# Four per-buffer dependency records become records of 512-column sub-blocks

### Which function is being tuned?

```python
def stick_breaking_core(q, k, v, q_pos, k_pos):
    z = jnp.einsum('bqhd,bkhd->bhqk', q.astype(jnp.float32), k.astype(jnp.float32)) * (DH_B ** -0.5)
    before = k_pos[None, :] < q_pos[:, None]
    log_beta = jax.nn.log_sigmoid(z)
    log_keep = jnp.where(before, log_beta - z, 0.0)
    log_keep_after = lax.cumsum(log_keep, axis=3, reverse=True) - log_keep
    a = jnp.where(before, jnp.exp(log_beta + log_keep_after), 0.0)
    return jnp.einsum('bhqk,bkhd->bqhd', a, v.astype(jnp.float32))

def stick_breaking_layer(x, norm_g, w_in, w_out, past_k=None, past_v=None):
    b, s, _ = x.shape
    h = rms_norm(x, norm_g)
    q, k, v, gate = jnp.split(h @ w_in, [D_B, 2 * D_B, 3 * D_B], axis=-1)
...
    return x + y, k, v
```

### What does the change do?

The slots of `qpad`, `kT`, `Vb` and `gT` become lists, one slot for each 512 columns (4 key tiles in `Vb`); a fifth in `kT` and `Vb` is for the sample's 16 new rows. A write names the sub-block that it fills, a read the one that it uses. The buffers, instructions and their order are the same.

```diff
-        QP = [P.slot("qpad%d" % s_) for s_ in range(2)]
+        QP = [[P.slot("qpad%d_%d" % (s_, b)) for b in range(4)] for s_ in range(2)]
...
-        KT = [P.slot("kT%d" % s_) for s_ in range(2)]
+        KT = [[P.slot("kT%d_%d" % (s_, b)) for b in range(5)] for s_ in range(2)]
...
-        VS = [P.slot("V%d" % s_) for s_ in range(2)]
+        VS = [[P.slot("V%d_%d" % (s_, b)) for b in range(5)] for s_ in range(2)]
...
-        GT = [P.slot("gT%d" % s_) for s_ in range(2)]
+        GT = [[P.slot("gT%d_%d" % (s_, b)) for b in range(4)] for s_ in range(2)]
...
-                tasks.append(lambda: P.dma("pool", Vs[:, 0:16, :], cvv[:, :, g * 128:(g + 1) * 128], writes=[VS[st_]]))
+                tasks.append(lambda: P.dma("pool", Vs[:, 0:16, :], cvv[:, :, g * 128:(g + 1) * 128], writes=VS[st_][0:4]))
...
-                                                      op=ALU.mult), reads=[PS[PJ], W32[IREC]], writes=[GT[st_]])
+                                                      op=ALU.mult), reads=[PS[PJ], W32[IREC]], writes=[GT[st_][t0 // 512]])
...
                 P.op("act", lambda e: e.activation(out=kTs[:, tk:tk + nt], in_=w32[IK][:, :nt], func=AF.Copy),
-                     reads=[W32[IK]], writes=[KT[st_]])
+                     reads=[W32[IK]], writes=[KT[st_][tk // 512]])
...
-                        op0=ALU.mult), reads=[PS[PJ]], writes=[QP[st_]])
+                        op0=ALU.mult), reads=[PS[PJ]], writes=[QP[st_][t0 // 512]])
...
                 P.op("dve", lambda e: e.tensor_copy(out=kTs[:, tk:tk + nt], in_=ps[PJ][:, :nt]),
-                     reads=[PS[PJ]], writes=[KT[st_]])
+                     reads=[PS[PJ]], writes=[KT[st_][tk // 512]])
...
                 P.op("pool", lambda e: e.tensor_copy(out=Vs[:p_, kt_:kt_ + n2, :], in_=sview[:, :, 128:256]),
-                     reads=[STG[si_]], writes=[VS[st_]])
+                     reads=[STG[si_]], writes=[VS[st_][kt_ // 4]])
...
                     P.op("pe", lambda e, h=h: e.matmul(
                         ps[ab][:pk, h * nqt:(h + 1) * nqt], kTs[:, kt * 128:kt * 128 + pk], qp[h][:, q0:q0 + nqt],
                         start=(h == 0), stop=False, skip_group_check=True),
-                        reads=[KT[st_], QP[st_]], writes=[PS[ab]])
+                        reads=[KT[st_][kt // 4], QP[st_][q0 // 512]], writes=[PS[ab]])
...
                 P.op("pe", lambda e: e.matmul(ps[ob][:, :n2], Vs[:pk, kt, :], w16[atb][:pk, :n2],
                                               start=st["first"], stop=st["last"]),
-                     reads=[VS[st_], W16[atb]], writes=[PS[ob]])
+                     reads=[VS[st_][kt // 4], W16[atb]], writes=[PS[ob]])
```

More of the change, by code:

```diff
@@ L291, in build_program @@
             for c in range(2):
-                P.op("pool", lambda e, s_=s_, c=c: e.memset(qpad[s_][c][:], 0.0), writes=[QP[s_]])
+                P.op("pool", lambda e, s_=s_, c=c: e.memset(qpad[s_][c][:], 0.0), writes=QP[s_])
         P.op("dve", lambda e: e.tensor_tensor(out=w32[0][:, 0:64], in0=lamv[:, 0, :], in1=lamv[:, 1, :], op=ALU.mult),
@@ L421, in cache_chunk @@
                     P.op("dve", lambda e: e.tensor_copy(out=kTs[:, c4 * 512:(c4 + 1) * 512], in_=ps[tb_][:, :]),
-                         reads=[PS[tb_]], writes=[KT[st_]])
+                         reads=[PS[tb_]], writes=[KT[st_][c4]])
                 for c4 in range(4):
@@ L465, in q0_c @@
                         in1=w32[ir][r0:r1, :nt], op0=ALU.mult, op1=ALU.mult),
-                        reads=[PS[PJ], SC, W32[ir]], writes=[QP[st_]])
+                        reads=[PS[PJ], SC, W32[ir]], writes=[QP[st_][t0 // 512]])
             def k0_c1(t0, nt, PJ, ir):
@@ L760, in s1 @@
                             ps[sbk][:pk, col:col + nq_], kTs[:, kt * 128:kt * 128 + pk], qp[c][:, qc],
-                            start=True, stop=(not diag)), reads=[KT[st_], QP[st_]], writes=[PS[sbk]])
+                            start=True, stop=(not diag)), reads=[KT[st_][kt // 4], QP[st_][q0 // 512]], writes=[PS[sbk]])
                         if diag:
@@ L793, in s3 @@
                             ps[ob][:, 0:2 * nq_], Vs[:pk, kt, :], w16[eb][:pk, m * 2 * nq_:(m + 1) * 2 * nq_],
-                            start=st["first"][m], stop=st["last"][m]), reads=[VS[st_], W16[eb]], writes=[PS[ob]])
+                            start=st["first"][m], stop=st["last"][m]), reads=[VS[st_][kt // 4], W16[eb]], writes=[PS[ob]])
                     sb_ = 4 + st["blk"]["par"]
@@ L805, in s3 @@
                         ps[ob][:, 0:2 * nq_], Vs[:pk, kt, :], w16[eb][:pk, m * 2 * nq_:(m + 1) * 2 * nq_],
-                        start=st["first"][m], stop=False), reads=[VS[st_], W16[eb]], writes=[PS[ob]])
+                        start=st["first"][m], stop=False), reads=[VS[st_][kt // 4], W16[eb]], writes=[PS[ob]])
                     P.op("pe", lambda e, m=m, ob=ob: e.matmul(
@@ L871, in p_og @@
                                                            in1=gTs[:, q0:q0 + nqt], op=ALU.mult),
-                         reads=[W32[e4], GT[st_]], writes=[W16[ot]])
+                         reads=[W32[e4], GT[st_][q0 // 512]], writes=[W16[ot]])
                 pq_add(par, 2, p_rs)
@@ L1001, in s6 @@
                             out=w16[ot][r0:r1, :nqt], in0=ps[ob][r0:r1, h * nqt:(h + 1) * nqt],
-                            in1=gTs[r0:r1, q0:q0 + nqt], op=ALU.mult), reads=[PS[ob], GT[st_]], writes=[W16[ot]])
+                            in1=gTs[r0:r1, q0:q0 + nqt], op=ALU.mult), reads=[PS[ob], GT[st_][q0 // 512]], writes=[W16[ot]])
                     queue_out_proj(widx, ot, st["blk"]["members"], 7, 3, tag)
```

### Where does the old version spend its time?

How to read it: one execution, slowest core, us unless ns; L and a number is a source line. 1 busy time by engine, 2 the same in 40 slices (tenths; PEclk the granted TensorE clock), 3 DMA queues, 4 the chain that set the end, 5 groups by cost and what they waited for, 6 DMA issues and landing times.

```text
span 6156.1 us, 89778 instructions; the slowest of 8 cores (6106.2 to 6156.1 us)
## 1 busy us (share of the span) xinstructions
PE 4238.2 (69%) x25384; PEld 2297.2 (37%) x25384; DVE 3383.5 (55%) x5772; ACT 3602.7 (59%) x6964; POOL 278.8 (5%) x464
## 2 busy tenths in 40 slices
PE   4777777766776777775577777775777777677456
PEld 2444444433332333332344444443333333233334
DVE  3444444444677766667344444443766667776434
ACT  3555555554677766667455555554766666776433
POOL 0000000000000000000000000000000000000010
PEclk9887777887999999998688888886999999999655
DMA  3110111111100111112111111110011110012576
GB/s 94 23 24 19 23 20 20 23 25 23 23 11 13 23 23 23 23 23 94 42 23 23 23 23 23 23 23 8 20 23 23 23 23 11 13 23 60 101 116 96
DMA packets 273079, 199.15 MB, mean 32 GB/s; under 512 B 43584, under 2 KB 257344, under 8 KB 272608
## 3 DMA queue, kind: packets, MB, share of 16 engines
q0 software_dynamic: 89856, 71.31, 8.6%
q1 hardware_dynamic: 182752, 122.11, 6.7%
HBM read 180.46 MB, written 84.21 MB: 43 GB/s over the span
## 4 chain that ended last, share of the span: by engine, by line
PE 48%; ACT 21%; DVE 14%; issue 13%; DMA 2%; POOL 1%; DVEq 1%; ACTq 0%; SPq 0%; POOLq 0%
PE ps L428 12%; ACT sb_w L780 5%; DVE sb_x_sb L650 5%; ACT sb_w L980 4%; PE ps L792 4%; PE ps L645 4%; PE ps L538 4%; ACT sb_w32all L934 4%; PE ps L919 3%; ACT sb_w L936 3%; PE ps L759 3%; PE ps L945 3%; DVE sb_w32all L963 3%; PE ps L796 3%; PE ps L374 2%
## 5 line engine op out<-in xcount | busy, mean ns | idle before, releaser
L650 DVE TENSOR_TENSOR sb_x_sb<-ps,sb_x_sb 128x512 f32<-128x512 f32 (+1 forms) x1056 | 720.5, 686 | 485.2 <-PE ps L645 445.1
L963 DVE TENSOR_TENSOR sb_w32all<-ps,sb_w32all 128x512 f32<-128x512 f32 (+1 forms) x1152 | 728.6, 632 | 187.2 <-PE ps L919 42.8
L936 ACT ACTIVATE sb_w<-sb_w32all 128x512 bf16<-128x512 f32 (+1 forms) x1288 | 756.6, 587 | 120.8 <-ACT sb_w32all L934 3.3
L428 PE MATMUL ps<-sb_hT,sb_wi 128*128 128x512 bf16 (+1 forms) x3456 | 792.5, 385 | 4.0 <-DVE sb_hT L383 4.0
L780 ACT ACTIVATE sb_w<-ps,sb_cf 128x512 bf16<-128x512 f32 (+2 forms) x1152 | 681.3, 615 | 188.3 <-PE ps L759 128.2
L934 ACT ACTIVATE sb_w32all<-ps 128x512 f32<-128x512 f32 (+1 forms) x1288 | 693.5, 538 | 157.6 <-PE ps L924 144.5
L980 ACT ACTIVATE sb_w<-sb_w32all 128x512 bf16<-128x512 f32 (+1 forms) x1288 | 734.8, 572 | 69.7 <-DVE sb_w32all L963 60.0
L645 PE MATMUL ps<-sb_wo,sb_w 128*128 128x512 bf16 (+1 forms) x1056 | 452.5, 451 | 447.1 <-DVE sb_x_sb L650 236.2
L945 PE MATMUL ps<-sb_w,sb_c 128*128 128x512 bf16 (+1 forms) x1288 | 485.2, 377 | 381.8 <-ACT sb_w L936 359.2
L919 PE MATMUL ps<-sb_qpad,sb_kT 128*128 128x256 bf16 (+2 forms) x2576 | 496.2, 275 | 277.0 <-DVE sb_w32all L963 206.9
L792 PE MATMUL ps<-sb_w,sb_Vb 128*128 128x256 bf16 (+2 forms) x2312 | 492.0, 288 | 235.5 <-ACT sb_w L780 177.8
(11 more groups left out here) (79 smaller groups left out, 4883.8 us busy)
## 6 DMA issues: line engine op xcount, KB each, us to landing
sb_wi<-win POOLq DMA_DIRECT2D x48, 1024.0 KB, 11.4
sb_x_sb<-xp SPq DMA_DIRECT2D x32, 512.0 KB, 19.5
v0p<-sb_stg SPq DMA_DIRECT2D x64, 256.0 KB, 2.6
k0p<-sb_stg SPq DMA_DIRECT2D x64, 256.0 KB, 2.4
k1p<-sb_stg SPq DMA_DIRECT2D x128, 128.0 KB, 1.9
v1p<-sb_stg SPq DMA_DIRECT2D x128, 128.0 KB, 1.9
yp<-sb_x_sb SPq DMA_DIRECT2D x32, 512.0 KB, 2.6
sb_stg<-ck SPq DMA_DIRECT2D x64, 256.0 KB, 6.9
```

The lines of the kernel that those rows point to most:

```text
L428: P.op("pe", lambda e, kc=kc: e.matmul(ps[PJ][:, :nt], wb[:, kc, col0:col0 + 128], hT[:, kc, t0:t0 + nt], start=(kc == 0), stop=(kc == 7)) ...
L650: P.op("dve", lambda e: e.tensor_tensor(out=x_sb[:nq, tq, half * 512:(half + 1) * 512], in0=ps[yb][:nq, :], in1=x_sb[:nq, tq, half * 512:( ...
L936: P.op("act", lambda e: e.activation(out=w16[spb][:pk, :n2], in_=w32[eb][:pk, :n2], func=AF.Ln, bias=1.0), reads=[W32[eb]], writes=[W16[spb]])
L963: P.op("dve", lambda e: e.tensor_tensor(out=w32[tb][:pk, :n2], in0=ps[ab][:pk, :n2], in1=w32[ra][:pk, :n2], op=ALU.add), reads=[PS[ab], W3 ...
```

### What were the times without the change?

| what | value |
|---|---|
| time, median of 2 runs (range) | 6118.54 us (6112.97 to 6124.1) |
| the profiled execution's own time | 6157.72 us |
| its span on the slowest core | 6156.1 us |
| TensorE matmul (PE) busy | 4238.2 us, 69% |
| VectorE (DVE) busy | 3383.5 us, 55% |
| ScalarE (ACT) busy | 3602.7 us, 59% |
| chain that ended last | PE 48%, ACT 21%, DVE 14%, issue 13% |

### What was predicted before the run?

VectorE's in-order tail was taken to limit each layer-1 prompt group's gain to about 2.4 us. Sixteen groups gain 38 us, so 6118.5 less 38 gives about 6080 us, range 6055 to 6112.

### Faster or slower?

Run time went down by 0.81%.

| | before | after |
|---|---|---|
| median of all executions (how many) | 6114.77 us (33) | 6101.05 us (34) |
| range | 6111.27 to 6294.66 us | 6055.22 to 6250.52 us |
| ratio | 1 | 0.9919, 95% interval 0.9897 to 0.9942 |
| profiled: cores 0 to 3 | 6106.2 to 6112.2 us, clock 0.862 to 0.865 | 6049.2 to 6058.7 us, clock 0.869 to 0.870 |

The change makes the kernel 0.81% faster: 6114.8 times 0.0081 is 50 us, by the interval 35 to 63 us. Read so, the full change took 6047.6 to 6054.8 us (47 dies).

A forecast was written before the change was run, and what follows sets the result against it.

The forecast's parts named there:

- the passage from projection to attention: Layer-1 prompt groups: first scores stop waiting for the last block's key copy, 51.1 us in 16 times; 38 us gained.
- Layer 0 and the sample: No gain: layer-0 transposes still wait for VectorE (63.3 us); the sample's first layer-1 key tile is written last.
- The rival: TensorE's list: 9 more waits for each of 48 groups at 0.28 us, 121 us, giving 6200 us; mostly expected covered.
- the gain of a group: Layer-1 prompt group start: VectorE's first attention copy stays behind the gate product, so about 2.4 us gained, not 3.2.
- the PSUM banks of the early work: Under VectorE's tail: first scores, both activations and two following matmuls can run in banks the tail has already left.

### Why was the prediction right, and where its sum was wrong?

The main cause. In the layer-1 prompt groups the first score matmuls no longer wait for the last block's q and k. Before, that wait was 51.1 us of idle TensorE in 16 times; with the full change it is gone, and with the slots of k and q alone split it is gone too and the 16 groups take 2517.4 to 2525.3 us on cores 0 to 3, as with the full change (2521.5 to 2524.6) and not the 2579.7 to 2583.3 of before. With V and the gate alone split the kernel took 1.0008 (0.9988 to 1.0028) of its old time.

- **Where and which way: right.** The forecast put the whole gain at the passage from projection to attention in layer 1 of the prompts. The traces have 59 us there, mean of four cores. Cores 0 to 3 were done 55.5 us earlier; the whole kernel, by its slowest core, gained 0.81% (0.58 to 1.03), 50 us, where 38 us were forecast.
- **Layer 0 and the sample: right.** They were forecast at nothing, and as means of four cores each moved by under 2 us (1.6 and 1.8 more). In layer 0 the transposes ahead of the scores wait for VectorE as before, 86.6 us on core 0 in both kernels.
- **The price of more waits on TensorE: right to discount, but not nothing.** The rival was 121 us, from nine more waits for each of 48 groups at 0.28 us. That 0.28 was idle time of the weight load while a matmul ran beside it (L949, 0.63 us from 1496.61 on), so it was no price of a wait. Layer 0 got the same finer slots and took 2184.7 to 2186.8 us, from 2182.6 to 2185.5. But with the slots of k and q alone split the kernel took 6038.1 to 6043.0 us (mean of a die's four cores, dies at their usual clock), and with all four split 6047.6 to 6054.8 (6049.8 to 6056.1 on the former's chip, with one VectorE instruction for each group left out): the slots of V and the gate, which gained nothing alone (1.0008), cost about 10 us on top. By which wait is not shown.
- **The step that failed: the gain of a group.** The forecast said that VectorE's list, whose first attention copy stands behind the projection's last work on VectorE (the tail), holds the gain to 2.4 us and not 3.2. The copy did move by 2.48 us, but it was not on the path. With the tail's last instruction left out the copy started 0.59 us earlier still, and the first attention weights on ScalarE didn't move (6.54 us after the gate's last exponential, 6.53 with the full change). ScalarE has three steps of exponential and logarithm to do ahead of those weights; its first step starts 3.36 us earlier, and all of that reaches the weights.
- **A term that was missing: the clock.** The forecast said nothing of it. Behind the wait TensorE ran at half clock for most of the stretch read (0.56 of full speed), and the third scores came late. With the wait filled by matmuls of no use, and nothing else changed, that went and the third exponential came 0.84 us earlier; the 16 groups gained 12 us.
- **A smaller miss in the same step.** The forecast had the PSUM banks of the early work free. One was not: by the code the second matmul behind the first logarithm (L949) writes the bank that the last block's q copy (L501) still reads. With the full change its weight load sat idle 0.38 us, and on cores 2 and 3 it started 0.11 to 0.12 us after the end of that copy in all 16 groups; a run with another bank was not made. Of the 0.84 us of the clock 0.27 seem to go back there: the third exponential is 2.85 us behind the first with the full change, and 2.58 with the wait filled.

So a group gains 3.36 + 0.84 - 0.27 = 3.93 us at its start (the first weights moved by 3.94), against the forecast 2.4. Over 16 groups that is 63 us; 59 were left at the groups' ends. The range of 6055 to 6112 held, but the 38 us of the forecast were a third too low for those groups. That the whole came out nearer to it, at 50 us, is in part luck: the 10 us that the slots of V and the gate seem to cost go the other way.

### What carries over to other kernels?

When a wait goes, follow the freed engine's head start to the next engine that has no slack, and don't stop at the first instruction that can't move: a copy that starts 2.4 us earlier says nothing until it is known that somebody waits for it. Check every operand of the instruction that waits: here the list of waits named only k, because k was written last, and with k alone split the wait moved to q (39.5 us in place of 51.1). Then measure which records pay: splitting k and q alone did better here, by about 10 us, than splitting all four. And ask what a gap does to the clock of the matmuls behind it; it is a cost that outlasts the gap.

### What did the runs show of the hardware?

The granted clock fell at waits shorter than the 3.2 us of the kernel before: with k alone split TensorE waited 2.5 us (39.5 us in 16 times), and on core 0 a stretch at the low level began within 2 us of the end of VectorE's tail, ahead of it or behind it, in 15 of the 16 groups. Matmuls whose results nobody reads were enough to keep it up: with 14 of them in each wait (the trace has 13, in 2.97 us) the stretch behind had 1.00 in place of 0.56, and no group of cores 0 to 3 fell to the low level, where before all did. That made the kernel before faster by 12 us in those groups though it did more work.
